# A gated expert layer: TensorE's loop written out, gated values turned by VectorE in 32x32 blocks

## What was changed

TensorE's loop over seven experts and the eighth call become a Python loop over eight, so that every expert's instructions are written out. The loops of the other engines stay. The up columns go to the four groups in pieces of 32: piece 4b + z of a tile's columns goes to group z, and stands in its stripe at block b. Block (z, b) of 32 tokens by 32 hidden units, turned where it stands, is then what a down matmul needs. VectorE does this with one `transpose` of 128 partitions in 32x32 blocks for each group of tokens and half, behind its products. The jobs "ET", their matmuls, ScalarE's copies of them and their PSUM banks go away, and a semaphore `hidT_turned` tells TensorE when the turned values are there.

```diff
@@ -220,7 +220,7 @@
 
 def expert_banks():
 
-    return [3, 4, 0, 1, 2, 3, 4, 5, 0, 1, 2, 4, 6, 7, 5, 3, 4, 5, 6, 7, 0, 1, 2]
+    return [3, 4, 0, 1, 2, 3, 4, 5, 4, 3, 4, 5, 6, 7, 0, 1, 2]
 
 
 def norm_jobs(*tag, blocks=range(TB)):
@@ -287,8 +287,8 @@
     j = [("GX", r, 0), ("GX", r, 1)]
     if r == "m":
         groups = lambda kind, half: [(kind, r, half, i) for i in range(TRIPLE)]
-        j += groups("EG", 0) + groups("EU", 0) + groups("EG", 1) + [("IX", r)] + groups("ET", 0) + groups("EU", 1)
-        return j + [("Y", r, 0), ("Y", r, 1)] + groups("ET", 1)
+        j += groups("EG", 0) + groups("EU", 0) + [("IX", r)] + groups("EU", 1)
+        return j + [("Y", r, 0), ("Y", r, 1)] + groups("EG", 1)
     j += [("EG", r, 0)] + [("SC", r, b, n) for b in range(TB) for n in range(2)] + [("EU", r, 0), ("ST", r)]
     for p in range(1, EX_PAIRS):
         j += [("EG", r, p), ("ET", r, p - 1), ("EU", r, p)]
@@ -592,7 +592,7 @@
         w_high = rounded("w_high", [NHIGH, TILE], arena_at + 4 * E.at)
         M = Views(TILE)
         gated = [M(TRIPLE, n) for n in UNITS_OF]
-        hidT_m = [M(TRIPLE, n // P, P) for n in UNITS_OF]
+        hidT_m = [M(TRIPLE, n) for n in UNITS_OF]
         kept_at = M.at
         y_last, selT_m = M(TRIPLE, Q_D), M(TRIPLE, SEQ)
         last_kept = arena[:, kept_at:M.at]
@@ -706,6 +706,7 @@
         top_free = [sem(f"top_free{k}") for k in range(NTOP)]
         top_in, raw_low_in = sem("top_in"), sem("raw_low_in")
         silu_hidT_in, y_in, xt_in = sem("silu_hidT_in"), sem("y_in"), sem("xt_in")
+        hidT_turned = sem("hidT_turned")
         tile_full = [sem(f"tile_full{k}") for k in range(NSLOT)]
         tile_free = [sem(f"tile_free{k}") for k in range(NSLOT)]
         bank_full = [sem(f"bank_full{k}") for k in range(NBANK)]
@@ -1363,13 +1364,14 @@
                 def up_tile(kind, half, k, e, o):
                     name, u = (kind, "m", half, k), UNITS_OF[half]
                     weights(name, e)
-                    w = tile_view(name, 2, QUADS * u)
+                    w = tile_view(name, 2, QUADS * u).rearrange("p q (b z f) -> p q z b f", z=QUADS, f=GROUP)
                     for q in range(2):
                         c = 2 * k + q
                         for i in range(TRIPLE):
                             for z in range(QUADS):
-                                mm = pe.matmul(o[i][GROUP * z:GROUP * (z + 1), 0:u], xg[:, c, GROUP * i:GROUP * (i + 1)],
-                                               w[:, q, u * z:u * (z + 1)], start=c == 0, stop=c == KC - 1)
+                                mm = pe.matmul(shaped(o[i][GROUP * z:GROUP * (z + 1), 0:u], u // GROUP, GROUP),
+                                               xg[:, c, GROUP * i:GROUP * (i + 1)], w[:, q, z, :, :], start=c == 0,
+                                               stop=c == KC - 1)
                             if c == KC - 1 and i < TRIPLE - 1:
                                 mm.then_inc(*end((kind, "m", half, i)))
                     mm.then_inc(*tile_end(name))
@@ -1380,11 +1382,6 @@
                         up_tile(kind, half, k, e, o)
                         if k == 0 and between is not None:
                             between()
-
-                def turn_gated(half, e):
-                    for i in range(TRIPLE):
-                        pe.wait_ge(*drained(("EU", "m", half, i), e))
-                        turn(("ET", "m", half, i), [gated[half][:, i, k * P:(k + 1) * P] for k in range(UNITS_OF[half] // P)], e)
 
                 def turn_sel(job, groups, e):
                     o = begin(job, e)
@@ -1401,11 +1398,11 @@
                     for c in range(4):
                         n = 4 * k + c
                         half = n >= HALF // P
-                        z, jb = divmod(n - half * HALF // P, UNITS_OF[half] // P)
+                        b = GROUP * (n - half * HALF // P)
                         for i in range(TRIPLE):
                             for q in range(QUADS):
                                 mm = pe.matmul(o[i // 2][GROUP * q:GROUP * (q + 1), Q_D * (i % 2):Q_D * (i % 2 + 1)],
-                                               hidT_m[half][:, i, jb, GROUP * z:GROUP * (z + 1)],
+                                               hidT_m[half][:, i, b:b + GROUP],
                                                w[:, c, Q_D * q:Q_D * (q + 1)], start=n == 0 and i != 1,
                                                stop=n == EX_CH - 1 and i != 0)
                             if n == EX_CH - 1 and i == 1:
@@ -1417,8 +1414,7 @@
                     up("EG", 0, e)
                     up("EU", 0, e)
 
-                    def first_half_turned():
-                        turn_gated(0, e)
+                    def next_tokens():
                         if follows:
                             pe.wait_ge(sel_ready, e + 2)
                             o = begin(("IX", "m"), e)
@@ -1428,13 +1424,11 @@
                         else:
                             turn_sel(("IX", "m"), (0, 1), e)
 
-                    up("EG", 1, e, first_half_turned)
+                    up("EG", 1, e, next_tokens)
                     up("EU", 1, e)
                     o = [begin(("Y", "m", n), e) for n in range(2)]
-                    for i in range(TRIPLE):
-                        pe.wait_ge(*drained(("ET", "m", 0, i), e))
+                    pe.wait_ge(hidT_turned, 2 * TRIPLE * e + TRIPLE)
                     down(0, e, o)
-                    turn_gated(1, e)
                     if follows:
                         pe.wait_ge(rows_fetched, at(e, 16, 16))
                         for hf in range(2):
@@ -1443,17 +1437,15 @@
                         turn_sel(("SX",), (2,), None)
                     for k in range(1, EX_PAIRS):
                         if 4 * (k + 1) > HALF // P >= 4 * k:
-                            for i in range(TRIPLE):
-                                pe.wait_ge(*drained(("ET", "m", 1, i), e))
+                            pe.wait_ge(hidT_turned, 2 * TRIPLE * (e + 1))
                         down(k, e, o)
 
                 gather([("GX", "m", 0), ("GX", "m", 1)], (sel_ready, 1), 0)
                 pe.wait_ge(flag_ready, 1)
                 more = pe.value_load(flag_word)
                 meanwhile()
-                with pe.Fori(0, EXPERTS - 1) as e:
-                    expert(e, True)
-                expert(EXPERTS - 1, False)
+                for e in range(EXPERTS):
+                    expert(e, e < EXPERTS - 1)
                 return more
 
             def experts(r, sel_sem):
@@ -2282,17 +2274,9 @@
                     for i in range(TRIPLE):
                         silu_gate(gated[half][:, i, :], ("EG", "m", half, i), UNITS_OF[half], e)
 
-                def hidden_turned(half, e):
-                    for i in range(TRIPLE):
-                        act.wait_ge(*full(("ET", "m", half, i), e))
-                        act.activation(flat(hidT_m[half][:, i, :, :]), out_of(("ET", "m", half, i))[:, 0:UNITS_OF[half]],
-                                       ACT.Copy).then_inc(*fr(("ET", "m", half, i)))
-
                 def expert(e, follows):
                     hidden(0, e)
-                    hidden_turned(0, e)
                     hidden(1, e)
-                    hidden_turned(1, e)
                     if follows:
                         gathered(e + 1)
                         act.wait_ge(hn_y_out, at(e, 16 * QUADS, 32))
@@ -3135,6 +3119,9 @@
                         v = gated[half][:, i, :]
                         dve.tensor_tensor(v, v, out_of(("EU", "m", half, i))[:, 0:UNITS_OF[half]],
                                           ALU.mult).then_inc(*fr(("EU", "m", half, i)))
+                    for i in range(TRIPLE):
+                        dve.wait_ge(*drained(("EU", "m", half, i), e))
+                        dve.transpose(hidT_m[half][:, i, :], gated[half][:, i, :]).then_inc(hidT_turned, 1)
 
                 def expert(e, follows):
                     if follows:
```

## What the kernel has to compute

```python
def swiglu(x, w_gate_up, w_down):
    g, u = jnp.split(x @ w_gate_up, 2, axis=-1)
    return (jax.nn.silu(g) * u) @ w_down

def moe_swiglu(xn, router_w, w_gate_up, w_down):
    ...
    for e in range(N_EXPERTS):
        out = out + combine[:, e:e + 1] * swiglu(xf, w_gate_up[e], w_down[e])
    return out.reshape(b_, s_, d_)
```

## Baseline

| | us |
|---|---|
| device time, median of 3 (2110.67 to 2112.97) | 2112.82 |
| span of the profiled execution | 2110.0 |
| PE busy in it | 2067.8 |
| DVE busy | 857.3 |
| ACT busy | 699.9 |

### Profiler output for the unedited kernel

The page is one execution under the profiler, slowest core; times in us unless marked ns, Lnnn a source line. Parts: engine busy times, 40 slices in busy tenths (PEclk is TensorE's granted clock), DMA queues, the critical chain, the costliest instruction groups (busy, mean ns, idle before and its releaser), DMA issues.

```text
span 2110.0 us, 40789 instructions
## 1 busy us (share of the span) xinstructions
PE 2067.8 (98%) x17747; PEld 1371.6 (65%) x17747; DVE 857.3 (41%) x1203; ACT 699.9 (33%) x950; POOL 46.7 (2%) x69
## 2 busy tenths in 40 slices
PE   9999999999999989989999999999999999999998
PEld 6888888888887343525344353524447888888887
DVE  6876655468764000000000000000024878677775
ACT  5565544455653000001000000001004455555552
POOL 5000000000000000000000000000000000000000
PEclk9999999999999999999999999999999999999999
DMA  9654655554557998999989898999998644455442
GB/s 300 163 183 154 228 190 180 177 197 155 200 180 277 382 413 332 412 355 391 403 346 412 333 413 334 411 358 388 418 394 324 206 146 159 147 195 185 140 160 81
DMA packets 174391, 570.95 MB, mean 271 GB/s; under 512 B 13209, under 2 KB 26273, under 8 KB 157570
## 3 DMA queue, kind: packets, MB, share of 16 engines
q1 hardware_dynamic: 165376, 546.74, 69.9%
q0 software_dynamic: 5280, 17.16, 2.5%
q10 hardware_dynamic: 3554, 4.33, 0.6%
HBM read 562.80 MB, written 5.39 MB: 269 GB/s over the span
## 4 chain that ended last, share of the span: by engine, by line
PE 97%; issue 2%; DMA 1%; DVE 0%; ACT 0%; DVEq 0%; POOL 0%; SPq 0%; ACTq 0%; POOLq 0%
PE bank L1016 39%; PE bank L1371 28%; PE bank L1407 13%; PE bank L1071 5%; PE bank L1089 3%; PE bank L1078 3%; PE bank L1022 1%; DMA ring<-moe_w_down 1%; PE bank L1115 0%; PE bank L1637 0%; PE bank L1644 0%; PE bank L1645 0%; PE bank L1665 0%; PE bank L1651 0%; PE bank L1643 0%
## 5 line engine op out<-in xcount | busy, mean ns | idle before, releaser
L1371 PE MATMUL bank<-ring,xT 128*32 128x512 f32 (+1 forms) x6144 | 591.9, 547 | 31.0 <-issue 31.0
L1016 PE MATMUL bank<-halves_r,x_both 128*128 128x512 f32 x2624 | 607.8, 390 | 0.0
L1016 PEld LDWEIGHTS bank<-halves_r,x_both 128*128 128x128 f32 x2624 | 489.9, 188 | 101.8 <-issue 1.5
L1371 PEld LDWEIGHTS bank<-ring,xT 128*32 128x32 f32 x6144 | 195.7, 111 | 419.6 <-issue 419.2
L2607 DVE TENSOR_TENSOR halves_r<-ring,halves_r 128x2048 fp32r<-128x2048 f32 x170 | 383.8, 2288 | 124.0 <-ACT halves_r L2025 122.9
L2025 ACT ACTIVATE halves_r<-ring 128x2048 fp32r<-128x2048 f32 x172 | 324.9, 1913 | 157.6 <-DMA ring<-w_in 69.7
L3136 DVE TENSOR_TENSOR arena<-arena,bank 128x512 f32<-128x512 f32 (+1 forms) x48 | 29.8, 621 | 773.8 <-PE bank L1371 772.4
L1407 PE MATMUL bank<-ring,arena 128*32 128x256 f32 x5376 | 293.4, 379 | 0.5 <-DMA ring<-moe_w_down 0.5
L1407 PEld LDWEIGHTS bank<-ring,arena 128*32 128x32 f32 x5376 | 175.7, 110 | 115.9 <-issue 5.2
L2288 ACT ACTIVATE arena<-bank 128x512 f32<-128x512 f32 (+1 forms) x48 | 22.6, 545 | 360.3 <-PE bank L1089 360.3
L2212 ACT ACTIVATE arena<-bank 128x512 f32<-128x512 f32 (+1 forms) x58 | 32.1, 554 | 285.0 <-PE bank L1371 252.4
(11 more groups left out here) (412 smaller groups left out, 1533.2 us busy)
## 6 DMA issues: line engine op xcount, KB each, us to landing
ring<-moe_w_gate_up SPq DMA_DIRECT2D x128, 1024.0 KB, 13.1
ring<-moe_w_down SPq DMA_DIRECT2D x112, 1024.0 KB, 11.4
ring<-w_in SPq DMA_DIRECT2D x99, 1024.0 KB, 5.2
ring<-moe_w_gate_up SPq DMA_DIRECT2D x128, 768.0 KB, 8.5
ring<-w_out SPq DMA_DIRECT2D x24, 1024.0 KB, 5.0
ring<-ffn_w_gate_up SPq DMA_DIRECT2D x20, 1024.0 KB, 5.3
ring<-ffn_w_down SPq DMA_DIRECT2D x11, 1024.0 KB, 4.9
ring<-w_in SPq DMA_DIRECT2D x18, 512.0 KB, 6.4
```

Source lines behind the costliest of these rows:

```text
L1016: return pe.matmul(o[:, a:a + n], x[:, c, b * P:(b + 1) * P], w[:, k, col:col + n], **flags)
L1371: mm = pe.matmul(o[i][GROUP * z:GROUP * (z + 1), 0:u], xg[:, c, GROUP * i:GROUP * (i + 1)], w[:, q, u * z:u * (z + 1)], start=c == 0, stop ...
```

## Timing with the edit

New time over old: 0.9725, so faster.

The changed kernel took 2054.07 us (median of 4 runs, 2053.91 to 2056.41) against 2112.89 us beside it: ratio 0.9725, 95% interval 0.9712 to 0.9739, so 58.8 us or 2.75% faster. The span of the profiled execution is 2054.6 us, against 2110.0 us before. That execution took 2056.41 us, the longest of the four; the other three lie within 0.3 us of 2054.

What follows compares the result with a forecast made beforehand. TensorE was taken as the expert stage's limit, with DMA close behind. Jumps 43 us plus turning 21 us made 64 us, or 2049 us; some 5 us for late weights gave 2054 us, range 2042 to 2080.

Steps and rivals of the forecast that it cites:

- the step in it that was not: Expert stage, DMA: 44.0 MB an expert at 413 GB/s is 107 us against about 110 for TensorE, slack about 3 us.
- 43 us for the loop's jumps: TensorE's expert loop: 5.3 us idle plus slow restart at the lower clock, 7.2 us per jump, 6 times.
- 21 us for the turning matmuls: TensorE, expert stage: removed turning runs of 1.53 and about 1.1 us, 2.6 us per expert, eight experts.
- 5 us given back to late weights: Expert stage: some 5 us added for weights that come late, taking 2049 us to 2054 us.
- the price of a jump: TensorE's jump back between experts: 5.3 us idle with "issue" counted at each of 6 jumps.
- What was expected to be free: Expert stage: strided reading in the up matmuls expected free; nothing counted for VectorE's six added transposes per expert.
- the rival that would have made the kernel slower: Up matmuls: reading runs of 32 floats slows them; 12% would cost 72 us, about 2121 us; chance of slower 0.04.

## Review

### Why the prediction was right, and the step in it that was not

The kernel was predicted at 2054 us, from 43 us for the loop's jumps, 21 us for the turning matmuls and 5 us given back to late weights. It took 2054.07 us, 58.8 us less than before. The mechanisms were the right ones, but that the number came out to 0.1 us is luck. In the profiled executions the jumps gave 43.6 us, the turning 18.4, and late weights took back 7.8: 54.2 us, not 59. The turning was priced too high and the late weights too low, and both errors promise too much. What fills the gap is 1.2 us between the expert stage and the span, and 3.4 us between the profiled executions and the medians; the medians put the late weights at 5 to 6 us.

**The main cause: TensorE no longer jumps back.** With the loop written out alone the kernel took 2066.4 us, 45.8 of the 58.8 us. In the kernel before, each of six jumps left TensorE idle for 5.1 to 5.3 us with nothing to wait for that the profile shows. Behind each, the 432 matmuls to the next job took 47.1 us start to start instead of 45.2. The windows of the kernel before show the second part as the clock: behind the jump that ends at 786 us it stood at 0.50, which is 1.2 GHz, for some four microseconds, and at 1.00 from 790 us on. Four microseconds at half speed are about the 1.9 us. The windows give busy time of PE, PEld, DVE, ACT and POOL, then PEclk, DMA share and GB/s:

```profile
780.60:786.00 5.40, 0.06 (x8) 0.05 (x7) 0.00 (x0) 1.81 (x3) 0.00 (x0) 0.74 1.01 416
786.00:788.00 2.00, 2.00 (x12) 0.56 (x16) 0.00 (x0) 0.00 (x0) 0.00 (x0) 0.50 1.02 422
788.00:790.00 2.00, 2.00 (x12) 0.40 (x8) 0.00 (x0) 0.00 (x0) 0.00 (x0) 0.50 1.02 411
790.00:792.00 2.00, 2.00 (x24) 0.61 (x20) 0.00 (x0) 0.00 (x0) 0.00 (x0) 1.00 1.00 414
```

Idle time and slow starts make 32.2 + 11.4 = 43.6 us in the two traces; 43 were predicted.

**What a jump waits for was not in the prediction.** It took the 5.3 us as the price of a jump. With all loops kept and the weight loads of experts 2 to 8 cut to a quarter of their bytes, the idle time was 2.8 us a jump: part of it comes from the weight traffic. The DMA view shows a candidate for the wait, a queue of kind "instruction" that moves packets of 16 KB, 11 to 13 per expert. In the kernel before none is on its way for the first 2.2 us behind the last matmul (780.6 us); one lands between 782.8 and 784.1 us, and TensorE restarts at 786.0. With the loads cut, the last matmul ends at 779.9 us, the packet lies between 779.2 and 780.5, and TensorE restarts at 782.5. So it restarts some 2 us behind the packet in both, and the packet comes some 2 us sooner where the DMA engines have less to do. Windows of 1.3 us, before and with the loads cut (packets, MB, share):

```profile
q8 instruction: 1, 0.02, 4.9%
```
```profile
q8 instruction: 1, 0.02, 5.1%
```

The Trainium skill, page "Runtime: NRT & Kernel Launch", section "Instruction fetch mechanics", says that each engine's code comes in by DMA of its own in blocks, ahead of use, and that a taken branch to code outside what is held waits for such a fetch. The two idle times (2.8 and 5.2 us) agree with it if the fetch has to share the DMA engines with the weights. Straight code shows no stall at DMA shares of 1.00 to 1.03. That the packet holds the code at the jump's target is inferred from its time, its size and its queue.

**The turning matmuls were worth 18.4 us, not 21.** The prediction added the lengths of the runs in the timeline, 1.53 us for 12 matmuls and 9/17 of 2.08 us. Each run overlaps the next group. From start to start they are 1.28 and 0.98 us, 2.26 us an expert.

**Late weights: the spare time was mis-sized.** In the profiled execution they cost 7.8 us, not 5 (by the medians 5 to 6). The prediction divided an expert's 44.0 MB of weights by 413 GB/s, got 107 us against 110 us of TensorE's work, and took the 3 us left as what made it tight. That was the step that failed: nothing is left. An expert moves 45.1 MB, as gathered tokens (0.52 MB), result rows (0.39) and code (0.2) come on top of the weights, and over a whole expert the full DMA engines moved 409 GB/s. That makes 110 us for an expert, just what TensorE needs (110.03 us with the loads cut to a quarter). A whole expert in the kernel before and in the changed one:

```profile
1144.53:1264.02 119.49, 114.38 (x1472) 49.56 (x1472) 4.53 (x10) 9.36 (x18) 0.94 (x1) 0.97 0.95 377
```
```profile
1110.18:1220.21 110.03, 110.03 (x1454) 47.77 (x1450) 7.75 (x16) 6.50 (x12) 0.94 (x1) 1.00 1.01 409
```

More than half of the loss lies in the last expert, 5.1 us at its first down tile. Ahead of that tile GpSimd gathers rows four times instead of once, 2.10 MB for 0.52. From the seventh expert's first down tile to the last one's the changed kernel's DMA engines were full and moved 46.85 MB, which took them 114 us. An ordinary expert first, then this one:

```profile
DMA packets 9000, 45.06 MB, mean 409 GB/s; under 512 B 818, under 2 KB 1202, under 8 KB 6941
q0 software_dynamic: 144, 0.52, 1.4%
```
```profile
DMA packets 9473, 46.85 MB, mean 411 GB/s; under 512 B 861, under 2 KB 1245, under 8 KB 7409
q0 software_dynamic: 576, 2.10, 4.6%
```

The spare time of a whole expert is not all, though. With the turning change alone, jumps kept, TensorE needs some 117 us an expert and the DMA has about 7 us to spare, yet late weights cost 8.3 us, 4.1 of them in the first seven experts, and the change gained only 11.6 us. With the loop written out alone there are by the same division some 2 us to spare, and the first seven experts never waited. What the first of these shares with the full change is that half 1 of the up phase is 1.3 us shorter, as the turning of half 0 stood in it. The ring holds five slots whatever is in them. The slots of half 1 hold 1.5 MB and are used up in 27.3 / 7 = 3.9 us each, while a down tile of 2 x 1,024 KB takes 5.1 us to bring at 413 GB/s. Before that the ring is full and the DMA idles in part (share 0.66 at 810 to 820 us with the turning alone). By this account the first down tile was just in time before, and late by up to 1.4 us once 1.3 us of TensorE's work ahead of it was gone. It is inferred from the rates and from these kernels; no kernel with another number of slots or another order was run. That the waits are for weights is shown: with the loads cut to a quarter they all vanish, and the changed kernel takes 2047.9 us.

**The two parts nearly add.** 45.8 us for the loop alone and 11.6 us for the turning alone make 57.4 us, against 58.8 us together. Within the expert stage of the profiled executions it is 42.4 + 8.1 = 50.5 against 54.2 us. The turning alone already paid 8.3 us for late weights and 2.0 us for slower restarts, the loop alone 1.2 us for late weights; the full change paid 7.8 us for both once.

**What was expected to be free was free.** Reading the up weights in runs of 32 floats, the rival that would have made the kernel slower, costs nothing: 432 matmuls take 45.28 us in the first expert of both kernels, 336 take 27.30. VectorE's transposes are off the path: three of 128x512 take 1.9 us and end 30 us before their use.

### What to carry to other kernels

Look for idle time with "issue" that comes back once per loop trip, and price it with the slow restart behind it: here 5.2 + 1.9 us for each jump of a busy TensorE. Part of it was there only because the weights kept the DMA engines full. Where the DMA is close behind, count every byte that it moves, not the weights alone, and divide by the rate that it holds over a whole period: here 45.1 MB at 409 GB/s for 44.0 at 413, which ate the 3 us thought to be spare. When a stage streams through a ring of slots, compare rates phase by phase too: a phase whose slots are small and quickly used, ahead of one with large slots, can run dry while the DMA engines had idle time a little earlier. And take the worth of pipelined instructions from start to start, not from the length of a run.

### What the runs showed of the hardware that was not expected

- TensorE's idle time at a loop's jump back depends on the DMA load: 5.1 to 5.3 us at a DMA share of 1.01, 2.6 to 3.0 us with the loads cut to a quarter.
- After an idle time of 2.6 to 3.0 us the clock fell in five cases and not in the sixth (the 432 matmuls took 46.57 to 48.23 us, and 45.28); what decides was not tested.
- Some 2 us ahead of each restart that was looked at, a 16 KB packet of an "instruction" queue landed, 2.2 us or more behind TensorE's last matmul with full weight traffic, and within 0.7 us of it with a quarter.
- Weight traffic at about 410 GB/s does not lengthen the up matmuls: 45.25 us for 432 with it, and the same with about 110 GB/s.
